# Eight convolution groups moved to the last block, and Toeplitz tiles of 16 channels in six slots

### What does this kernel compute?

```python
D_MODEL = 1024; BATCH = 8; SEQ = 4096; D_CONV = 1024; D_GMLP = 1024; CHUNK = 128; CONV_WIDTH = 31
h = rms_norm(x, norm_g) * (1.0 + scale[:, None, :]) + shift[:, None, :]
z = einsum("bsd,de->bse", h, w_in)                       # d 1024, e 6144
a, a_glu, a_gate, u, v, b_gate = split(z)                # 1024 columns each
a = a * sigmoid(a_glu)
a = depthwise_conv(a, conv_w, width 31, centred) + conv_b
y_a = silu(layer_norm(a)) * silu(a_gate)
v = layer_norm(v)                                        # then per head and chunk of 128 positions:
v = einsum("hpq,bnqhd->bnphd", w_s, v) + b_s
y_b = u * v * silu(b_gate)
x = x + gate[:, None, :] * einsum("bse,ed->bsd", concat([y_a, y_b]), w_out)
return rms_norm(x, final_g)
```

### What was edited?

Tiles of 16 channels (two groups, 512 KB) in six slots, so the SBUF and the bytes are the same and the loads are 64 instead of 32. The slots of groups: blocks 1 to 4 have 3, 2, 2, 2 in v slots; blocks 5 and 6 stay at 3, 2, 3, 2; block 7 has 2, 2, 2, 2. So block 1 has groups 16 to 32, block 2 33 to 49, block 3 50 to 66, block 4 67 to 83, block 5 84 to 101, block 6 102 to 119, block 7 120 to 127. Since block 7 has groups in its v slots now, its v passes have two pairs of banks. The Gw load stays behind group 3 of a chunk (it was written with `GPU`, which was 4). The first C tiles are loaded after v slot 3 of block 7, behind the last C store; their statistics and norms come one u slot later, and c_norm(3) after the last spatial.

```diff
-    TU = 32
+    TU = 16
     GPU = TU // CG
     NTU = D // TU
-    NTS = 3
+    NTS = 6
...
         if i == NB - 1:
-            return [0] * 4, [0] * 8
-        return [3, 2 + (i < 5), 3, 2], [1] * 8
+            return [2] * 4, [0] * 8
+        return [3, 2, 2 + (i > 4), 2], [1] * 8
...
-                    load_T((n - 60) // 2)
+                    load_T(n - 60)
+                    load_T(n - 59)
 
             load_Gw(0)
-            load_T(2)
+            load_T(4)
+            load_T(5)
...
-                    if k % GPC == GPU - 1 and 1 <= ch < NB - 1:
+                    if k % GPC == 3 and 1 <= ch < NB - 1:
                         load_Gw(ch + 1)
...
-                    if i == NB - 1 and q == 1:
+                    if i == NB - 1 and q == 3:
                         for t in range(4):
                             load_C(t)
...
-                    if i == NB - 1 and 3 <= c < 7:
-                        c_stats(c - 3)
                     if i == NB - 1 and c >= 4:
-                        c_norm(c - 4)
+                        c_stats(c - 4)
+                    if i == NB - 1 and c >= 5:
+                        c_norm(c - 5)
                 spatial(i, 7)
+
+            c_norm(3)
```

### What did one profiled run look like?

The page is one execution under the profiler, slowest core; times in us unless marked ns, Lnnn a source line. Parts: engine busy times, 40 slices in busy tenths (PEclk is TensorE's granted clock), DMA queues, the critical chain, the costliest instruction groups (busy, mean ns, idle before and its releaser), DMA issues.

```text
span 1016.5 us, 18137 instructions; the slowest of 8 cores (1010.6 to 1016.5 us)
## 1 busy us (share of the span) xinstructions
PE 973.7 (96%) x5944; PEld 481.4 (47%) x5944; DVE 550.7 (54%) x1052; ACT 418.6 (41%) x722; POOL 91.5 (9%) x157
## 2 busy tenths in 40 slices
PE   0699999999999999989999999999999999999997
PEld 0444444444445555545555554444444444444443
DVE  4653445444336766656676756665453735437244
ACT  2452443444325636454535442255244252442512
POOL 1000101101100000000001000010110101111000
PEclk9889999999999999999999999999999999999999
DMA  8995597787677878687858864356656445482342
GB/s 272 330 315 164 202 252 179 223 249 194 179 196 238 257 247 236 209 275 193 289 160 256 245 176 141 89 155 220 191 172 217 125 165 173 143 262 85 124 142 108
DMA packets 125241, 204.52 MB, mean 201 GB/s; under 512 B 82333, under 2 KB 90525, under 8 KB 117199
## 3 DMA queue, kind: packets, MB, share of 16 engines
q1 hardware_dynamic: 120399, 186.32, 58.4%
q0 software_dynamic: 2304, 8.39, 5.3%
q10 hardware_dynamic: 2448, 8.65, 2.3%
HBM read 160.99 MB, written 50.74 MB: 208 GB/s over the span
## 4 chain that ended last, share of the span: by engine, by line
PE 93%; DMA 3%; SPq 1%; DVE 1%; issue 1%; ACT 0%; POOL 0%; POOLq 0%; DVEq 0%; ACTq 0%
PE ps L789 32%; PE ps L840 22%; PE ps L754 20%; PE ps L890 10%; PE ps L781 2%; PE ps L735 2%; DMA sb_ada<-w_mod 2%; PE ps L816 1%; PE ps L798 1%; PE ps L722 1%; DMA sb_T<-taps_scratch 1%; SPq L451 1%; PE ps L769 1%; DVE sb_accq L1136 0%; ACT sb_hT L940 0%
## 5 line engine op out<-in xcount | busy, mean ns | idle before, releaser
L789 PE MATMUL ps<-sb_hT,sb_wb 128*128 128x512 bf16 x1024 | 239.1, 379 | 0.4 <-ACT sb_vhat L1079 0.2
L754 PE MATMUL ps<-sb_wa,sb_hT 128*128 128x512 bf16 x960 | 210.0, 379 | 0.9 <-ACT sb_hT L940 0.9
L754 PEld LDWEIGHTS ps<-sb_wa,sb_hT 128*128 128x128 bf16 x960 | 93.3, 98 | 112.2 <-issue 3.0
L789 PEld LDWEIGHTS ps<-sb_hT,sb_wb 128*128 128x128 bf16 x1024 | 93.5, 97 | 95.9 <-issue 0.5
L840 PE MATMUL ps<-sb_wout,sb_ybt 128*128 128x512 bf16 (+1 forms) x520 | 121.1, 376 | 0.0
L840 PE MATMUL ps<-sb_wout,sb_sga 128*128 128x512 bf16 (+1 forms) x520 | 121.1, 376 | 0.0
L890 PE MATMUL ps<-sb_wb,sb_hT 128*128 128x512 bf16 x512 | 114.7, 379 | 0.0
L789 PE MATMUL ps<-sb_hT,sb_wg 128*128 128x512 bf16 x512 | 111.8, 379 | 0.0
L1211 DVE SCALAR_TENSOR_TENSOR sb_Gt<-sb_th,ps 128x512 bf16<-128x512 bf16 x64 | 43.6, 686 | 111.4 <-PE ps L754 110.3
L1090 ACT ACTIVATE sb_sgb<-ps 128x512 bf16<-128x512 f32 x64 | 38.2, 596 | 137.3 <-PE ps L789 137.3
L978 ACT ACTIVATE sb_Gp<-sb_Gw 128x336 bf16<-128x336 bf16 x128 | 94.1, 775 | 0.0
(11 more groups left out here) (88 smaller groups left out, 885.9 us busy)
## 6 DMA issues: line engine op xcount, KB each, us to landing
sb_T<-taps_scratch SPq DMA_DIRECT2D x32, 1024.0 KB, 9.3
sb_xt<-x SPq DMA_DIRECT2D x32, 512.0 KB, 9.1
sb_hT<-hT_scratch SPq DMA_DIRECT2D x16, 1024.0 KB, 9.8
sb_xres<-x SPq DMA_DIRECT2D x32, 512.0 KB, 5.1
out<-sb_xres SPq DMA_DIRECT2D x31, 512.0 KB, 3.5
sb_Gw<-glu_scratch SPq DMA_DIRECT2D x8, 1344.0 KB, 13.7
conv_scratch<-sb_Gw SPq DMA_DIRECT2D x8, 1029.0 KB
sb_ada<-w_first SPq DMA_DIRECT2D x16, 512.0 KB, 17.4
```

The lines of the kernel that those rows point to most:

```text
L754: mm = pe.matmul(ps[:, b, :], lhsT=hT[:, (t // 4) % 2, j, (t % 4) * 128:(t % 4) * 128 + 128], rhs=wa[:, s, j, 512 * u:512 * u + 512], star ...
L789: mm = pe.matmul(ps[:, b, :], lhsT=w[:, j, c * 128:(c + 1) * 128], rhs=hT[:, n % 2, j, :], start=(j == 0), stop=(j == KD - 1))
```

### How fast was the old version?

| | us |
|---|---|
| median of three runs | 1017.44 (1016.77 to 1147.31) |
| the profiled execution | 1018.02 |
| its span, slowest core (4) | 1016.5 |
| its spans, all cores | 1010.6 to 1016.5 |
| PE busy | 973.7 (96%) |
| VectorE (DVE) busy | 550.7 (54%) |
| ScalarE (ACT) busy | 418.6 (41%) |
| GpSimd (POOL) busy | 91.5 (9%) |

### What did the forecast say?

PE's work and waits bound the kernel. 1016.5 - 3.4 (T wait) + 0 (groups) + 0.2 (claims) + 0 (C tiles) = 1013.3 us for the slowest core; forecast time 1014.6, between 1014.8 and 1014.2; range 1012.8 to 1018.4.

### Faster or slower?

Run time stayed within half a per cent, down by 0.38%.

| | before | after |
|---|---|---|
| median, us | 1017.62 | 1013.25 (1012.37 to 1014.71) |
| ratio | | 0.9962 [0.9948, 0.9977] |
| the profiled execution, us | 1018.02 | 1014.71 |
| span of its slowest core | 1016.5 (core 4) | 1013.1 (core 6) |
| spans of the other cores | 1010.6 to 1016.4 | 1009.2 to 1010.8 |

Seven runs of the kernel before stand behind its median, and three of them, at 1147 to 1203 us, were slow runs that the ratio leaves out.

The account below looks back on a forecast made before the run.

Parts of the forecast that it names:

- The T wait (part 2, -3.4 us): Block 3: smaller T tiles in six slots lengthen the lead from nine groups to eleven, removing PE's 3.4 us wait.
- The walk over the leads: T loads, all blocks: shortest lead 19.3 us, before blocks 5 and 6, exceeds the 15.3 us the late tile needed.
- rival (a): T loads: the wait stays or moves, the gain is given back, 1017.4 to 1018.6 us; chance 0.14.
- my own sign: T loads: on all cores PE has no wait for T, or one under 1 us.
- The claims (+0.2 us): v passes and block 7's second u wait for vhat to empty PSUM banks: 0.2 us in all, ends 0 and 1.5.
- the small wait at block 7's second u: Block 7: the second u claims the last pass's bank after 3.86 us and should wait 0.1 to 0.3 us.
- The C tiles (0): Block 7: later C loads, C(1) perhaps 1.3 us late, which PE bears; cost 0, ends 0 and 2 us.
- Rival (b): Block 7: C tiles late after the moved C store, PE loses 7.5 us, 1022.1 us; chance 0.10.
- The slack of 2.5 us: Block 7: PE bears 2.5 us of C lateness, ub ending at 663.6 and the second gate claiming its bank at 666.2.
- The Gw loads (0): SP's queue: Gw(4) and Gw(5) go out behind the hT load, and Gw(6) lands in time, covered by 2 us.
- The stop at k = 35: Block 2, worst case: SP stuck some 8 us at a Gw load, the next T tile needed over 20 us later.
- Rival (c): Whole kernel: more is won, 1011 to 1012.8 us, by a less blocked queue and a better slowest core; chance 0.08.

Follow-up runs that it names:

- 4: Kernel before, with the Gw loads of chunks 2 to 7 cut from 42 windows to one: 1013.2 us.
- 5: Kernel before, with each block's load of the next hT issued behind the DMAs of the first v slot: 1014.65 us.
- 2: Kernel before, with T tiles of 16 channels in six slots but the old slots of groups: 1014.26 us, ratio 0.9962.
- 3: Kernel before, with T tiles of 16 channels in five slots, keeping the old lead of nine groups: 1022.39 us.
- experiment 1: Changed kernel, but with T tiles of 32 channels in three slots as before, so only the groups and C loads moved: 1020.7 us, ratio 1.0032.
- experiment 8: Changed kernel, with the first C loads held back until the b of u slot 5 in block 7 is filled: 1017.94 us.
- Experiment 7: Changed kernel, but with T tiles of 32 channels in three slots and Gw loads of chunks 2 to 7 cut to one window: 1012.16 us.
- Slots alone with hT behind: Changed kernel, but T tiles of 32 channels in three slots and the hT load behind the first v slot's loads: 1016.97 us, ratio 1.0011.
- 9: The changed kernel measured again beside three other kernels: 1013.39 us against 1015.88 before, ratio 0.9974.

### Why was the prediction right, point by point?

**The T wait (part 2, -3.4 us): right, and it is nearly the whole gain.** The wait of 3.4 us is gone from block 3 and the slowest core is 3.4 us shorter. That the clog behind Gw made it is shown by 4 and 5, that the lead and not the size cures it by 2 and 3. The 2 us that the prediction takes from the Trainium skill, page "DMA: Bandwidth & Descriptors", section "Anatomy of one DMA", are given there for DMAs issued from GpSimd, and the T loads are issued from SP. What halving does to a landing is seen in 3.

**The walk over the leads: the shortest was not the tightest.** I compared 19.3 us, the shortest lead, with 15.3 and called it safe, and against rival (a) I set that the shortest leads lie ahead of a Gw load. They do. But the tile behind the Gw load of k = 83 and its hT load landed at 531.27 + 15.44 = 546.71, which is 27.0 us after Gw's issue at 519.71, and PE wanted it at 546.85 - 0.19 = 546.66. The margin that I gave as 4 us was nil on that core. This is also the place where experiment 1 breaks, and where rival (a) comes true with less lead: with four slots block 5 takes 58.84 us on core 2. And the 15.3 us came from another place: the issue of hT behind Gw took 4.3 to 7.64 us on the eight cores in block 3 before, and takes 7.0 to 10.65 in block 5 now.

**The walk left out block 0, and there the lead is shorter still.** From group 1 to group 12 lie four u slots and ten groups, 4 x (3.46 + 0.22) + 10 x 0.20 = 16.7 us, less than the 19.3 that I called the shortest. In the profiled execution of the changed kernel no core waited there. But experiment 8 is the changed kernel up to block 7, and its core 5 waited 1.9 us for T in block 0, as core 2 did in experiment 2. The chain of that core:

```profile
297.67 2.90 SPq L467
...
300.62 12.11 SPq L479
...
313.31 11.80 DMA sb_T<-taps_scratch
...
325.25 0.36 PE ps L784 x8
```

Again a Gw load holds up the issue behind it, here that of a w_out load. Cores 1 and 6 of the same run waited 0.9 us in block 5 and 0.6 in block 6. So the wait of block 3 is cured, but by my own sign, under 1 us on all cores, waits for T are not gone in every execution.

**The claims (+0.2 us): mis-sized, they cost nothing.** Block 7's v phase is 15.44 us (15.4 forecast), its u phase 29.41 before and after, and PE's lists of waits have no row for vhat on any core, so the small wait at block 7's second u did not come. Before, each core had one of 0.2 us (cores 0 and 6 had 0.7), on core 5 in block 1; the change took it away. Over the eight blocks the slots give back 373.40 - 373.04 = 0.36 us, where I had a net of +0.2; block 6 is 0.28 shorter and blocks 1 to 4 come out within 0.2 us of the 46.8 forecast. Experiment 7 points the same way.

**The C tiles (0): right, with more room than I gave.** Shifted by the 3.4 us, I had the store at 634.2, the wants for C(0) to C(3) at 652.4, 656.0, 661.3, 665.5 and the gates at 661.06; measured 634.31, 652.48, 656.15, 661.41, 665.54 and, by the chain, 661.20. The landings were overpriced: the store was through after 5.9 us at most on core 6 and 6.8 on core 5, not 7.6, and SP issued all nine loads in 8.5 and 9.0 us, not 15.3. Rows of a batch that competes with hT and yb loads were the wrong ones for a batch that is alone. C(1), for which I feared +15.5, came with no wait by +15.9 here (656.15 - 640.22), and in experiment 8 it was there by +7.4 (660.36 - 653.00). Rival (b) was several us from deciding: 8 brought the loads 12.7 us later and cost block 7 of core 5 only 48.33 - 44.86 = 3.5 us. The slack of 2.5 us that I gave PE came out as about 2.8.

**The Gw loads (0): right.** Gw(4) and Gw(5) went out behind hT as forecast, and the list of ScalarE's waits has no row for Gw on any core. The stop at k = 35 was longer than the 8 us that I gave it: the T load behind Gw(3) took 11.9 us to issue on core 7 and 14.9 on core 2. Nothing waited for it.

**The sum.** 1014.8 by the profiled execution stands against 1014.71, 1014.2 by the median against 1013.25. That the first agrees is partly luck: core 4 and core 6, the slowest before and after, both started late, as shown below. Over the eight blocks core 6 took 373.04 us where core 4 had taken 376.79, which is 3.75 less, but it began them at 287.99 for 287.51, which gave 0.5 back. By the ratio the gain is 3.9 us, where the forecast from the median had 1017.44 - 1014.6 = 2.8. Rival (c) held 1011 to 1012.8 and said that the slowest core may come closer to the best one. It does, from 1016.5 - 1010.6 = 5.9 us to 1013.1 - 1009.2 = 3.9, and core 2 gained 5.9 us; part of the cause is one that nothing in the prediction named, the clock after a T wait (below).

### What carries over to other kernels?

In a queue that issues in order, look in the timeline for issues that take several us instead of 0.3, and at the load ahead of them. In the rows shown here it was the one of many short runs: the load behind it was delayed, and the one behind that landed late. Measure a lead from that slow load's issue to the use of the tiles behind the pair, not from a tile's own issue; and when groups or slots are shifted, list for each block again, the first one too, which loads become neighbours. Before buffers are cut up, try to reorder the queue: here one moved load did as much as smaller tiles, more slots and moved groups.

### What did the runs show of the hardware that was not expected?

**A wait can cost more than its length.** Busy time by stretch of the kernel before, cores 1, 2 and 4 in this order, just behind the T wait (the clock is the third number from the end):

```profile
447.00:449.00 2.00, 2.00 (x6) 0.76 (x5) 0.00 (x0) 0.00 (x0) 0.00 (x0) 0.50 0.78 305
```

```profile
447.00:449.00 2.00, 2.00 (x7) 0.76 (x5) 0.43 (x1) 0.62 (x1) 0.00 (x0) 0.51 0.56 201
449.00:451.00 2.00, 2.00 (x8) 0.72 (x6) 0.00 (x0) 0.00 (x0) 0.00 (x0) 0.63 0.72 174
```

```profile
449.00:451.00 2.00, 2.00 (x11) 0.87 (x9) 0.21 (x1) 0.22 (x1) 0.00 (x0) 1.00 0.66 264
```

On core 1 (2.64 us of wait, PE back at 444.88) and core 2 (3.25, back at 446.46) the granted clock fell to 0.50, the lower level of 1.2 GHz, just after PE had gone on; on core 4 (3.43) and core 7 (3.17) it stayed at 1.00. Block 3 was 4.3 and 4.9 us longer than the 47.24 of core 5 on the first two, that is the wait and 1.7 us more, and 3.4 and 3.2 on the others, the wait alone. The length of the wait alone is not what decides. Slots alone with hT behind had the same after 3.85 us on core 1: block 5 took 53.89 for 47.05, 3.0 more than the wait:

```profile
551.00:553.00 2.00, 2.00 (x6) 0.76 (x5) 0.00 (x1) 0.00 (x0) 0.00 (x0) 0.50 0.65 270
```

The Trainium skill, page "TensorE: Matmul & The Clock Gate", section "HAM oscillation — how this bites in real kernels", says that a matmul engine that waits long enough for data loses its full clock and pays on the work behind it. Cores 1 and 2 agree; cores 4 and 7 waited as long and paid nothing. So a T wait has a spread of cost that the forecast did not have; it counted the wait alone.

**What sets the slowest core now lies in the first phase.** Core 4 before, core 2 before and core 6 after, 54 to 60 us:

```profile
54.00:60.00 6.00, 6.00 (x21) 2.33 (x20) 0.75 (x1) 3.00 (x5) 0.24 (x1) 0.71 0.99 315
```

```profile
54.00:60.00 6.00, 6.00 (x40) 3.11 (x39) 0.75 (x1) 3.20 (x6) 0.04 (x1) 0.96 0.98 309
```

```profile
54.00:60.00 6.00, 5.78 (x19) 2.24 (x19) 0.77 (x2) 3.11 (x6) 0.55 (x1) 0.67 0.98 315
```

PE waits for VectorE several times between 21 and 52 us (on core 6 after, 5.1, 1.5, 1.3, 2.2 and 1.3 us), and from 48 to 54 us the clock of all three is at 0.50. Then one core or another gets its clock back later than the rest: 0.71 and 0.67 against 0.96, and 21 and 19 matmuls recorded against 40. Its block 0 starts at 287.5 (core 4 before) and 288.0 (core 6 after), where most stand at 284 to 285.5. Two other runs show the same: core 5 of 5 (clock 0.70, start 287.5) and core 1 of 9 (0.79, 286.6) are the slowest of their runs. The change does not touch this stretch. With the T wait gone it is what is left between 1010 and 1013 us; no run here was made on it.
